# Stage ends of an eight-core diffusion step: barriers of semaphores alone, without GpSimd's drain

### What does this kernel compute?

```python
u = rmsnorm(h, norm_mix) * (1 + scale1) + shift1
z, xbc, dt, q, k, v, o, i, f, gates = split(u @ w_in)
xbc = silu(dwconv1d(xbc)); x, B, C = split(xbc)
y_f, s_f = ssd_chunked(x, dt[0], A[0], B, C, s0[0])          # and the same flipped: y_b, s_b
y_ssd = rmsnorm((y_f + y_b + ssd_d * x) * silu(z), ssd_norm) @ w_o_ssd
h_f, C_f, n_f, m_f = mlstm_chunked(q, k, v, i[0], f[0], C0)  # and flipped
y_ml = (rmsnorm(h_f + h_b, ml_norm) * sigmoid(o)) @ w_o_ml
h = h + gate1 * ((sigmoid(g_ssd) * y_ssd + sigmoid(g_ml) * y_ml) @ w_out)
u = rmsnorm(h, norm_ffn) * (1 + scale2) + shift2
g, val = split(u @ w_up)
y = rmsnorm(h + gate2 * ((silu(dwconv2d(g)) * val) @ w_down), final_norm)
```

### What does the change do?

All eight `nc.Block()` become `nc.Block(no_gpsimd_drain=True)`: at the end of each block GpSimd's queue of transfers is not drained. In `clear_sems` the barrier that follows the clearing becomes `all_engine_barrier(sem_only=True)`: the engines meet by semaphores and none is drained. Nothing else differs.

```diff
 def clear_sems(nc, first=0):
     nc.clear_and_free_semaphores(OPEN[first:])
-    nc.all_engine_barrier()
+    nc.all_engine_barrier(sem_only=True)
     del OPEN[first:]
...
@@ norm_mix, project, ssd_states, ssd_forward, mlstm_states, mlstm_forward, out_proj, ffn @@
-        block = ctx.enter_context(nc.Block())
+        block = ctx.enter_context(nc.Block(no_gpsimd_drain=True))
```

### What does the profiler show before the change?

One profiled execution on the slowest core, in us unless ns is written; L12 is line 12 of the kernel. 1 busy time (PEld: TensorE's weight loads), 2 busy tenths in 40 slices (PEclk: granted clock), 3 DMA queues, 4 the chain that ended last, 5 costly groups with the idle time before them and its releaser, 6 DMA issues. The chain is left out here.

```text
span 1052.7 us, 14611 instructions; the slowest of 8 cores (1040.8 to 1052.7 us)
## 1 busy us (share of the span) xinstructions
PE 904.3 (86%) x5612; PEld 795.6 (76%) x5612; DVE 555.5 (53%) x951; ACT 431.6 (41%) x847; POOL 163.2 (15%) x192
## 2 busy tenths in 40 slices
PE   4599999989989999999865687786498878999996
PEld 1378999969979999788643576676498876988884
DVE  2534367663233344110034674457758569999984
ACT  4353322231136544120118042534554466565652
POOL 0300000000001311101151202000435301111110
PEclk9799999989989999999978686769699889999997
DMA  8733455454464767314155173550254335656620
GB/s 266 246 120 109 142 165 166 147 183 158 164 205 123 216 216 222 127 40 125 50 154 187 54 222 107 167 186 1 102 191 146 128 140 182 218 201 211 209 82 24
DMA packets 65782, 160.63 MB, mean 153 GB/s; under 512 B 6512, under 2 KB 31264, under 8 KB 64816
## 3 DMA queue, kind: packets, MB, share of 16 engines
q1 hardware_dynamic: 59728, 138.73, 42.0%
q0 software_dynamic: 5984, 20.96, 5.1%
HBM read 139.32 MB, written 20.35 MB: 152 GB/s over the span
## 5 line engine op out<-in xcount | busy, mean ns | idle before, releaser
L277 PE MATMUL acc<-uh,wh 128*128 128x274 f32 (+3 forms) x616 | 165.0, 322 | 2.1 <-issue 2.1
L1009 DVE TENSOR_TENSOR wl<-raw,wh 128x1024 fp32r<-128x1024 f32 x58 | 70.9, 1225 | 181.4 <-ACT wh L893 181.2
L277 PE MATMUL acc<-uh,wl 128*128 128x274 f32 (+3 forms) x616 | 162.8, 319 | 0.0
L277 PE MATMUL acc<-ul,wh 128*128 128x274 f32 (+3 forms) x616 | 162.7, 319 | 0.0
L277 PEld LDWEIGHTS acc<-uh,wh 128*128 128x128 f32 x616 | 114.9, 191 | 16.7 <-issue 16.5
L277 PEld LDWEIGHTS acc<-ul,wh 128*128 128x128 f32 x616 | 115.9, 191 | 0.0
L277 PEld LDWEIGHTS acc<-uh,wl 128*128 128x128 f32 x616 | 115.6, 191 | 0.0
L893 ACT ACTIVATE wh<-raw 128x1024 fp32r<-128x1024 f32 x58 | 61.4, 1061 | 106.0 <-DMA raw<-in_w_in_ch 98.1
L2648 PE MATMUL acc_o<-a_hi,wh_o 128*128 128x274 f32 x192 | 59.4, 309 | 13.1 <-DVE a_lo L2674 11.0
L3027 DVE SCALAR_TENSOR_TENSOR y<-gp,par,y 128x128 f32<-128x128 f32 (+1 forms) x176 | 64.9, 368 | 7.2 <-ACT gp L2939 1.7
L2844 PE MATMUL uacc<-u,wh_u 128*128 128x274 f32 x176 | 52.5, 298 | 6.1 <-DVE u L3015 5.1
(11 more groups left out here) (412 smaller groups left out, 1911.8 us busy)
## 6 DMA issues: line engine op xcount, KB each, us to landing
raw<-in_w_in_ch SPq DMA_DIRECT2D x53, 512.0 KB, 5.7
raw_u<-in_w_up SPq DMA_DIRECT2D x44, 512.0 KB, 4.5
raw<-in_w_ada SPq DMA_DIRECT2D x38, 512.0 KB, 6.1
raw<-in_w_o SPq DMA_DIRECT2D x24, 512.0 KB, 3.9
raw_d<-in_w_down SPq DMA_DIRECT2D x22, 512.0 KB, 3.7
scr_xbc<-branch POOLq DMA_DIRECT2D x10, 576.0 KB, 8.3
raw<-scr_xbc SPq DMA_DIRECT2D x9, 640.0 KB, 7.4
wa<-in_w_ada SPq DMA_DIRECT2D x10, 512.0 KB, 11.0
```

The costliest lines, as they stand in the source:

```text
L277: ins = pe.matmul(acc[:, bank, 0:n], w, act[:, kt, t0:t0 + n], start=(kt == 0 and s), stop=(last_k and e))
L1009: dve.tensor_tensor(lo, w, hi.bitcast(F32), ALU.subtract).then_inc(lo_done, 1)
```

### What were the times without the change?

| | |
|---|---|
| time, median of 3 runs | 1051.63 us (1050.75 to 1057.47) |
| the profiled execution's own time | 1054.45 us |
| its span (slowest core, core 2) | 1052.7 us |
| spans of the 8 cores | 1040.8 to 1052.7 us |
| mean granted TensorE clock | 0.911 to 0.922 |
| busy share PE / DVE / ACT / POOL | 86 / 53 / 41 / 15 % |
| end of the projection to the start of the SSD chunk states | 522.4 to 531.6 us |

### What happened to the run time?

The kernel now needs 0.82% less time.

The time went from 1053.69 us to 1045.35 us (medians of seven runs each): ratio 0.9918, 95% interval 0.9894 to 0.9942, so 6 to 11 us less. The 1051.63 us of the table ahead is the median of the first three of the seven runs before. One run before, of 1102.75 us, fell in a slower state of the chip that comes with any kernel, and the ratio leaves it out.

What follows compares the result with a forecast made beforehand. Stages run in series, each ended by an all-engine barrier, so exposed barrier time adds to the span. 1051.6 - 6.0 - 0.6 - 1.0 = 1044.0 us, range 1040.5 to 1050.0.

Steps and rivals of the forecast that it cites:

- nearly all exposed barrier time is at the projection's end: Projection's closing barrier: only there GpSimd enters with fresh stores behind it; TensorE idles 9.22 us, 7.7 us after the issue ended.
- The size of the gain at the gap: Projection's end: the gap after the last store's issue falls from 7.7 us to 0.8 to 2.5 us, taking 6.0 us off.
- The bound taken from the other clearing stage end: At the other stage end with a clearing, ScalarE restarts after 0.76 us, two barriers and a clearing included.
- The prediction's way to lose everything: Projection's end: the clearing itself waits for outstanding stores, so no gain; with less lucky load alignment across cores, about 1054 us.
- at least 5 of the 7.7 us behind the issue: Projection's end: stores land 2.3 us after issue, so at least 5 us is the drain and the clearing, not transfer.
- The 0.6 us from six other stage ends: Six other stage ends: ends without a clearing expose about 0.3 us; 0.1 us saved at each, 0.6 us together.
- The 1 us from the clock: Next stage's first transposes: a short gap keeps the granted clock up from 0.54; GpSimd's multiplies set the pace, saving 1 us.
- nothing else moves: Rest of the kernel: store queue's data are needed a stage later, and last-stage weight prefetches follow its own work; no change.

### Why was the prediction right, and which of its terms were not?

**Where the time is.** The prediction said that nearly all exposed barrier time is at the projection's end, where GpSimd comes last and with stores just issued. That was right and is the main cause of the result. In the trace of the kernel before, GpSimd's drain at the end of the projection's block is a record of 6.92 us, with nothing beside it, since the other engines had drained by then; without it TensorE's idle time there fell from 9.22 to 2.40 us on every core. With the blocks' drains alone removed and the second barrier as before, it was 2.49 us; with only the second barrier changed, 9.14 us. With both parts of the change at the projection's end alone it was 2.40 us, and with both everywhere else 9.22 us. So the main cause of the faster kernel is the missing 6.92 us drain of GpSimd at the end of the projection's block, worth 6.8 us; the measured 6 to 11 us hold this.

**The size of the gain at the gap.** The prediction took 6.0 us off, leaving 0.8 to 2.5 us behind the issue of the last store. It was 6.8 us, and 0.87 us are left (522.44 - 521.57). The bound taken from the other clearing stage end, 0.76 us for two barriers and a clearing, was the better number than the middle of the range. The prediction's way to lose everything, a clearing that itself waits for the outstanding stores, did not happen: the clearing's own drain took 0.37 us directly behind the last store.

**What the wait is for.** The prediction put at least 5 of the 7.7 us behind the issue to the drain and the clearing, since the stores land in 2.3 us. That held: with GpSimd waiting until all its stores had landed, and the drain only then, the drain still took 6.52 us, as long as it runs past the last issue in the kernel before (6.53 us). Landing lay inside that time and added nothing to it; without any drain, a wait for it alone costs 2.1 us. "DMA: Bandwidth & Descriptors" of the Trainium skill, under "Anatomy of one DMA — SWDGE (gpsimd) path", fits a transfer from GpSimd as about 2.0 us plus its bytes at 436 GB/s; the estimate for 256 KB is 2.6 us, and the trace has 2.3. By that page too the landing is not what the drain spends its time on.

**The 0.6 us from six other stage ends.** This term failed. The prediction read about 0.3 us of exposed time at the norm stage's end and took 0.1 us off at each of six ends; at the end of the SSD outputs TensorE was idle for 1.05 us, and neither fell. At the norm stage's end TensorE's idle time rose from 0.32 to 0.44 us, at the end of the SSD outputs from 1.05 to 1.13; after the mLSTM outputs ScalarE's fell from 5.19 to 5.11. With the whole change except at the projection's end the time was that of before, ratio 1.0004 (0.9954 to 1.0053), too wide to tell 0.6 us; the traces tell it. At these ends GpSimd's drain had finished before the last engine arrived or took 0.05 us, so there was nothing to remove. The form without it has one more semaphore instruction on each of the other engines, behind its drain. TensorE's idle time at the norm stage's end is 0.44 us in all four kernels with this form there and 0.32 us in the six without it; that the added instruction is what costs the 0.12 us was not tested by itself. The norm stage's end, kernel before (core 2) and after (core 0):

```profile
L312 PEldq DRAIN  x1: 2203/2203/2203, 79.0 to 79.0; - x1
L312 PEldq EVENT_SEMAPHORE  x1: 51/51/51, 81.4 to 81.4; - x1
```

```profile
L312 PEldq DRAIN  x1: 2207/2207/2207, 78.6 to 78.6; - x1
L312 PEldq EVENT_SEMAPHORE  x2: 51/51/51, 80.9 to 81.1; - x2
```

**The 1 us from the clock.** The mechanism was right on six of eight cores, the size was not. The first 20 transposes took 2.38 us there in place of 3.8 to 4.5, at a granted clock of 1.00, which is 2.4 GHz; two cores still fell to the lower level and took 3.9 and 4.0 us. But the stage of the SSD chunk states took 43.8 us in the mean of the cores before and 43.5 after, 0.3 us less. In the 9 us behind the first transposes the clock was no better than before: 0.81 on core 0 after, as on core 2 before, and 0.83 to 0.84 in the mean of the cores in both kernels. The window before, core 2 (the granted clock is the number behind POOL's busy time):

```profile
536.00:545.00 9.00, 5.94 (x34) 3.66 (x34) 2.04 (x4) 2.05 (x2) 5.71 (x4) 0.81 0.84 221
```

GpSimd's first multiply of the stage began 2.6 us after TensorE's start in place of 3.5 (means of the cores), its eighth 19.1 in place of 19.6, and at the stage's end 0.3 us were left. So the time that the clock gave back was 0.9 us at first, near the 1 us counted, and two thirds of it were lost on the way; what took them is not shown. "TensorE: Matmul & The Clock Gate" of the Trainium skill says in Part 1 that the gate has two levels only, full and half; the first 20 transposes ran at 1.00 on six cores after and at 0.50 on two cores before, and a mean of 0.81 is by that page a stretch that spent part of its time at half.

**The sum.** The three terms were 6.0, 0.6 and 1.0; they came out at 6.8, about 0 and 0.3, 7.1 in place of 7.6: the gap was undersized by 0.8 us, the other two oversized by 1.3 us together. That the sum came so close is in part luck, as these errors cancel, and the measured 6 to 11 us could not tell 7.1 from 7.6. The claim that nothing else moves held as far as the traces show it: the stages from the SSD outputs on took 473.4 us before and 474.3 after, in a scatter of about 3 us between kernels that share them.

**What stays open.** Why that drain is so long. It is not the landing of the stores. It has to do with transfers issued since the drain before: a drain behind none takes 0.05 us once GpSimd's own work is done, and with a further drain ahead of the last 18 stores the last one fell to 2.9 to 3.3 us, of which all but 0.78 us passed before the last store had landed. But with 52 more transfers it was 5.81 us, not longer. Nor is it told why two other drains of GpSimd are cheap behind the same 79 transfers (all that GpSimd issues in the projection) with the last store still outstanding: the clearing's own took 0.37 to 0.39 us, and the second barrier's behind it 0.055 us. The profile calls all of them DRAIN.

### To carry to other kernels

Read a stage's end by the sequencers' drain records, engine by engine: the drain that ends last is the cost, and it isn't in any busy share. If GpSimd has issued transfers in a stage and enters the barrier last, its drain at the block's end can cost several times a transfer (6.9 us against 2.3). What the data need is a wait on the stores' semaphores, which this kernel already has a stage later, off the path. Where GpSimd is idle long before the barrier, the form without its drain brought nothing here, and at one end TensorE's idle time was 0.1 us longer with it.

### What was unexpected of the hardware?

- GpSimd's drain at the end of a block with 79 transfers takes 6.52 us when every transfer has landed. In stages in which GpSimd issued none and had finished its work it takes 0.04 to 0.05 us. The drains around the clearing of the semaphores take 0.37 and 0.055 us behind the same 79 transfers.
- The output projection's block, with 3 early transfers by GpSimd, had a drain of 2.61 us, but most of that is a running operation:

```profile
L2468 POOLq DRAIN  x1: 2607/2607/2607, 837.9 to 837.9; - x1
```

```profile
837.81 2.40 POOL L2509 TENSOR_TENSOR wl_o<-raw,wh_o 128x1024 fp32r<-128x1024 f32 x1 [4.15 <-ACT wh_o L2561]
```

  The subtraction ends at 840.21 and the drain at 840.53 us. A drain's length holds the engine's own unfinished work too, so it is read beside the last operation. The 0.32 us past it are more than the 0.07 us at the end of the SSD chunk states and of the mLSTM chunk states, where GpSimd was also at work but had issued no transfer.
- The clearing of 68 semaphores took 0.40 us and that of 11 took 0.09 us, both small beside the gap.
- The length of the drain is the same to a few ns on all cores (6.923 to 6.925 us, and 5.805 to 5.807 with the additional transfers), which speaks for a fixed piece of work and against contention. With one more drain halfway it differed by 0.4 us between the cores, and ended on each 0.78 us after the last store had landed.
